# Issuing the diagonal-block read and the inverse stores of a chunked RWKV-7 kernel from GpSimd's queue instead of SyncE's

**Profile.** One profiled execution on the slowest core, in us unless ns is written; L12 is line 12 of the kernel. 1 busy time (PEld: TensorE's weight loads), 2 busy tenths in 40 slices (PEclk: granted clock), 3 DMA queues, 4 the chain that ended last, 5 costly groups with the idle time before them and its releaser, 6 DMA issues. The chain is left out here.

```text
span 3769.0 us, 60565 instructions
## 1 busy us (share of the span) xinstructions
PE 3494.0 (93%) x25742; PEld 3367.2 (89%) x25742; DVE 1748.3 (46%) x2100; ACT 1108.4 (29%) x1294; POOL 834.2 (22%) x1494
## 2 busy tenths in 40 slices
PE   8999999986999999899999989999976699999998
PEld 7999999986888998898998888989874699999998
DVE  6333333214455555545555555455433554554554
ACT  2000000003334434433344334333322433333432
POOL 0000000001243333333434243333305002203112
PEclk9999999998999999999999999999987899999999
DMA  4111111215444445444444444445324555555564
GB/s 158 69 69 69 69 69 69 76 39 171 134 128 131 129 142 153 126 134 127 141 131 134 149 118 139 129 126 154 108 82 174 172 175 177 169 194 177 186 214 136
DMA packets 338448, 494.35 MB, mean 131 GB/s; under 512 B 219762, under 2 KB 282754, under 8 KB 306308
## 3 DMA queue, kind: packets, MB, share of 16 engines
q1 hardware_dynamic: 325364, 460.64, 39.4%
q10 hardware_dynamic: 12240, 28.77, 2.0%
q0 software_dynamic: 576, 1.08, 0.1%
HBM read 412.49 MB, written 77.90 MB: 130 GB/s over the span
## 5 line engine op out<-in xcount | busy, mean ns | idle before, releaser
L510 PE MATMUL st_acc<-st_xh,st_wh 128*128 128x364 f32 (+1 forms) x2688 | 948.4, 353 | 23.2 <-DVE st_wl L470 23.2
L510 PE MATMUL st_acc<-st_xh,st_wl 128*128 128x364 f32 (+1 forms) x2688 | 898.3, 334 | 0.0
L510 PE MATMUL st_acc<-st_xl,st_wh 128*128 128x364 f32 (+1 forms) x2688 | 896.2, 333 | 0.0
L510 PEld LDWEIGHTS st_acc<-st_xh,st_wh 128*128 128x128 f32 x2688 | 521.0, 194 | 34.8 <-issue 23.4
L440 ACT ACTIVATE st_wh<-st_raw 128x2048 fp32r<-128x2048 f32 x168 | 321.5, 1914 | 746.6 <-PE st_acc L510 739.0
L510 PEld LDWEIGHTS st_acc<-st_xh,st_wl 128*128 128x128 f32 x2688 | 520.4, 194 | 4.5
L510 PEld LDWEIGHTS st_acc<-st_xl,st_wh 128*128 128x128 f32 x2688 | 518.7, 193 | 0.0
L470 DVE TENSOR_TENSOR st_wl<-st_raw,st_wh 128x2048 fp32r<-128x2048 f32 x168 | 394.9, 2351 | 250.2 <-ACT st_wh L440 250.2
L175 PE MATMUL fr_acc<-fr_xh,fr_wh 128*128 128x364 f32 x1584 | 354.6, 332 | 1.6 <-issue 1.6
L175 PE MATMUL fr_acc<-fr_xl,fr_wh 128*128 128x364 f32 x1584 | 349.2, 328 | 0.0
L175 PE MATMUL fr_acc<-fr_xh,fr_wl 128*128 128x364 f32 x1584 | 349.1, 328 | 0.0
(11 more groups left out here) (213 smaller groups left out, 5167.9 us busy)
## 6 DMA issues: line engine op xcount, KB each, us to landing
st_raw<-in_w_in SPq DMA_DIRECT2D x168, 1024.0 KB, 5.3
tl_raw<-in_w_proj SPq DMA_DIRECT2D x48, 1024.0 KB, 5.1
tl_raw<-in_w_out SPq DMA_DIRECT2D x48, 1024.0 KB, 4.9
fr_raw<-in_w_in SPq DMA_DIRECT2D x33, 1024.0 KB, 4.8
z<-st_stage SPq DMA_DIRECT2D x168, 182.0 KB, 5.4
z<-fr_stage ACTq DMA_DIRECT2D x33, 548.0 KB, 2.7
tl_gate<-z SPq DMA_DIRECT2D x64, 192.0 KB, 2.5
zrk<-z SPq DMA_DIRECT2D x68, 128.0 KB, 5.2
```

The costliest lines, as they stand in the source:

```text
L510: mm = pe.matmul(self.acc[s][:, w], wt[s][:, k * P:(k + 1) * P], x[:, k, w], start=(k == 0 and wt is self.wh and x is self.xh), stop=(k == ...
```

**Old kernel.**

- time, median of 3 runs: 3768.52 us (3768.39 to 3782.06)
- the profiled execution's own time: 3770.99 us
- its span: 3769.0 us
- TensorE matmul busy: 3494.0 us (93%)
- VectorE / ScalarE / GpSimd busy: 1748.3 / 1108.4 / 834.2 us
- mean granted TensorE clock: 0.961

**Computes.**

```python
def mixer_layer(h, ...):
    z = rms_norm(h, norm_g) @ w_in                 # 2048 -> 11392 columns, 1024 + 64 tokens
    ...
    S, y = wkv7_scan(S0, r, decay, k, v, -kk, kk * a)
    ya = (group_norm(y) + bonus) * silu(g_r) @ w_proj_a
    yb = u * chunk_spatial_mix(layer_norm(vg)) * silu(g_g) @ w_proj_b
    return h + (sigmoid(gate_a) * ya + sigmoid(gate_b) * yb) @ w_out

def wkv7_scan(S0, r, w, k, v, a, b):
    def step(S, inp):
        Sa = einsum('bhvk,bhk->bhv', S, a_t)
        S = S * w_t + Sa * b_t + v_t * k_t          # outer products
        return S, einsum('bhvk,bhk->bhv', S, r_t)
```

**Modification.** The read of the diagonal blocks into `blocks` and the two stores of the inverted blocks into `inv_t` are taken out of SyncE's program and put into GpSimd's, in slot 2 of the chunk, right before and right after the inversion, with the waits that they had. The store into `inv_a` and the loads of `t` and `tt` stay on SyncE, the latter behind a wait for the two stores.

```diff
@@ s_blocks
             for h in range(2):
                 sp.dma_start(heads[h, :, 0:CH * CH].rearrange("u (s t) -> s u t", t=CH), at[H2[h], :, :]
                              ).then_inc(at_stored, 16)
-            sp.wait_ge(at_stored, 32 * (c + 1))
-            after(sp, inv_stored, 32 * c)
-            sp.dma_start(grown, inv_a[:, 0:BASE * CH].rearrange("x (i e) -> x i e", e=CH)[:, :, 0:BASE]
+        def p_blocks(pool, c):
+
+            pool.wait_ge(at_stored, 32 * (c + 1))
+            after(pool, inv_stored, 32 * c)
+            pool.dma_start(grown, inv_a[:, 0:BASE * CH].rearrange("x (i e) -> x i e", e=CH)[:, :, 0:BASE]
                          ).then_inc(at_taken, 16)
@@ after p_inverse
+        def p_return(pool, c):
+
+            pool.wait_ge(upper_ready, c + 1)
+            if c == 0:
+                pool.wait_ge(inv_zeroed, 32)
+            after(pool, t_loaded, 64 * c)
+            for m in range(2):
+                pool.dma_start(inv_t[m, :, 0:BASE * CH].rearrange("x (i e) -> x i e", e=CH)[:, :, 0:BASE],
+                             blocks[:, m, :, :]).then_inc(inv_stored, 16)
         def s_inverse(sp, c):
 
             heads = inv_t.rearrange("m (u h j) e -> m h u (j e)", h=2, j=J)
-            sp.wait_ge(upper_ready, c + 1)
-            if c == 0:
-                sp.wait_ge(inv_zeroed, 32)
-            after(sp, t_loaded, 64 * c)
-            for m in range(2):
-                sp.dma_start(inv_t[m, :, 0:BASE * CH].rearrange("x (i e) -> x i e", e=CH)[:, :, 0:BASE],
-                             blocks[:, m, :, :]).then_inc(inv_stored, 16)
             sp.wait_ge(inv_stored, 32 * (c + 1))
@@ pool_slot
                 if o == 2:
+                    p_blocks(pool, c)
                     p_inverse(pool, c)
+                    p_return(pool, c)
```

**Effect.** The edit cost 0.60% of the run time.

The changed kernel takes 3791.38 us (median of ten runs, 3781.76 to 3798.58), the kernel before 3768.45 us (3761.07 to 3782.06): slower by 0.6%, ratio 1.0060 (95% interval 1.0046 to 1.0073), about 23 us. The busy times hardly move (TensorE 3495.5 us against 3494.0); the span of the profiled execution grows from 3769.0 to 3789.2 us, and the time lies in TensorE's waits.

What follows compares the result with a forecast made beforehand. TensorE's own work plus late chunk data bound the mixing stage; 23 x 4.5 - 10 x 1.9 = about 85 us, less some slack, plus a lower clock, about 90 us, gave 3860 us, between 3785 and 3960.

Steps and rivals of the forecast that it cites:

- What bounds the stage: Mixing stage: TensorE's own work plus late chunk data; the wait for the inverted blocks is 74.5 us in 22 of 33 chunks.
- The direction: Whole kernel: slower, with chance 0.81, against 0.12 for the same and 0.07 for faster.
- the queue's longer way: Read and two stores on GpSimd's queue: higher latency than on SyncE's, about 4.5 us more per chunk.
- the late chunks' saving: Ten chunks where SyncE is late, between the copy and the load: 6.4 us saved in each.
- 4.5 us more per chunk through GpSimd's queue: Moved transfers: 1.5 to 2 us more for the read, 2.5 to 3 us more for the two stores.
- 23 x 4.5 us in the chunks where SyncE waited for the inverse: 23 of 33 chunks, where the load follows the copy's end by 2.33 us: the full 4.5 us added in each.
- The ten chunks with SyncE late: Chunks where the load comes 8.74 us after the copy: 6.4 us saved, 4.5 us lost, net gain 1.9 us each.
- The rival: GpSimd's transfers nearly as quick as SyncE's: 1 us lost per chunk, late chunks shed 3 us each, near 3762 us; faster 0.07.
- A lower clock after the longer stalls: Whole kernel: with less slack in chunks that did not wait, takes the sum from about 85 to about 90 us.

**Why the prediction was right or wrong.**

The main cause of the measured loss is the order of the transfers. Once GpSimd issues the read of the diagonal blocks, SyncE no longer waits until the matrix is stored, and in every third chunk it begins its next five transfers (0.54 MB) ahead of the read. In these chunks the read took 3.31 us from issue to first use instead of 2.22, the inverse began later and more often met a second weight split (VectorE's operation of 2.3 us on a streamed weight tile, during which GpSimd's operation does not end), and TensorE's wait for the inverted blocks rose from 3.71 to 7.11 us a chunk. With SyncE held until the read had landed, the changed kernel took 3767.41 us, beside 3768.17 for the kernel before: all of the 23 us was gone. With the read alone moved the kernel lost 41 us, and the same hold took the loss to 18 us; with the stores alone moved it gained 15 us. So the order costs some 23 us, and the rest of the read's cost (18 us) and the stores' gain (15 us) nearly cancel.

- *What bounds the stage: a chain of store, read, inverse, stores and load, paid as TensorE's wait.* Right. The wait grew by 26.5 us where the time grew by 23; with two of the 14 steps of the inverse left out the change fell by 51 us to 3739.92 us.
- *The direction.* Slower, as forecast, by 0.6% and not by 2.4%, and in part by luck: the two effects that the prediction named, the queue's longer way and the late chunks' saving, cancel (3767.41 us with SyncE held). What made the kernel slower is an order that it did not look for.
- *4.5 us more per chunk through GpSimd's queue, between SyncE's 2.0 us and the 7.5 us of GpSimd's small loads.* This is the step that failed: the term was mis-sized. Measured in the ten chunks that had not waited: 0.36 us more to the read's issue, 0.27 for the read and 0.81 from the copy's end to the load, 1.4 us in all, and 0.75 in the inverse (three more operations in ten chunks met a split): 2.2 us of chain. The small loads took 7.6 us in the changed kernel too, while GpSimd's read took 2.4 and its stores 2.1. A landing time read in another phase was no bound for this one. The Trainium skill, in "DMA: Bandwidth & Descriptors", section "Latency and other measured facts", gives a first byte after about 1 us for transfers begun by GpSimd and 0.6 us for SyncE's. That difference of 0.4 us is also the one between the read's two landings here, 2.4 and 2.0 us; first bytes are not in the trace.
- *23 x 4.5 us in the chunks where SyncE waited for the inverse.* All 23 were priced alike, and in full. In fact TensorE had not waited at all in ten of them: there the chain grew by 2.2 us, slack took 0.8, and the wait grew by 1.41. In the ten that the transfers overtake it grew by 3.40 us, of which 1.62 stayed with SyncE held. That the freed SyncE would begin something else first was given no cost.
- *The ten chunks with SyncE late gain 6.4 us and lose 4.5, net 1.9.* The net was near (the wait fell by 2.07 us), by luck. The chain fell by 3.69 us there: 4.12 less from the copy's end to the load (8.41 to 4.29), 0.43 more before. In six of the ten the wait was gone, so that the rest saved nothing; in four GpSimd's stores landed late, behind a weight load that SyncE had just begun.
- *The rival: about 1 us lost a chunk, 3 us shed in each late chunk, 3762 us.* Its mechanism is real, and its sizes were nearer than the forecast's; it lost to the overtaking. With SyncE held, the wait fell by 2.29 us in the late chunks and rose by 1.24 and 1.62 us in the other two kinds, and the time was that of the kernel before.
- *A lower clock after the longer stalls, some 5 us of the sum.* No run shows it: TensorE's busy time grew by 1.5 us, the granted clock was 0.958 after and 0.961 before.

The part of the second split is read from the trace, not taken away by a run: operations of GpSimd that begin within a split end with it (2.23 us for an operation of 0.24). In the overtaken kind of chunk such hits rose from 1.4 to 2.0 a chunk and fell to 1.5 with SyncE held. The Trainium skill states the mechanism in "SBUF — State Buffer", section "SBUF: two separate sides": a VectorE operation with two SBUF inputs and a GpSimd operation that reads SBUF exclude each other, and the one that starts first holds the shared pair of ports for its whole instruction. The trace agrees: the operation begun 0.17 us into a split of 2.29 us ends 0.11 us after it.

**What to carry to other kernels.**

Moving a transfer to another engine's queue gives up its place among the transfers it left behind: look at what the freed engine will begin next, and whether that gets ahead of the moved one. Price each moved transfer on its own: here the stores alone gained 15 us, and the read alone lost 41. A latency for a queue is taken from rows of the same stage and load, or given as a wide bound.

**What the runs showed of the hardware.**

- A small transfer on a queue of its own is not free of another queue's transfers. On GpSimd's queue the 32 KB read took 2.71 us from issue to first use with SyncE's five transfers held until it had landed, 3.31 with them begun just ahead, and 4.39 with them begun together with it, the first 0.27 us before it (means over ten chunks; the same read took 2.22 us on SyncE's queue with the five behind it).
- The same holds for GpSimd's two 32 KB stores: both had landed 2.8 us after the first one's issue in six chunks, and 4.8 to 6.5 us in four in which SyncE had just begun a 1 MB load and a 182 KB store (no run took these away).
- SyncE issues sooner after the same store than GpSimd: where both waited for it, by 0.27 us in all 21 chunks (1366.60 and 1366.87 us in one). The wait that was added on SyncE for the event that GpSimd waited for put SyncE's transfers first, and that kernel was 43 us slower than the change.
- GpSimd's issue of the read took 0.70 us and of a store 0.67, SyncE's 0.33 and 0.43 (medians).
- The profile counts the 102 moved transfers as 32 packets each on GpSimd's queue (q0, 576 to 3840 packets) and 528 on SyncE's (q1, 325364 to 271508).
